# Expert 0 as the fixed first item: four weight chunks loaded during mixing, and row lists read without the table

## The chip, the core and the metric

The kernel runs on one core of a Trainium2 chip. The metric is the device time of one execution in microseconds (us). The core has five engines that run their own instruction streams and meet through semaphores: TensorE (PE; its weight loads are PEld), VectorE (DVE), ScalarE (ACT), GpSimd (POOL) and SyncE (SP). SP here only issues DMAs. DMAs issued by SP, ACT and POOL are carried out by the core's 16 DMA engines.

## The reference, cut to what matters

One step of a decoder layer for 1024 prompt tokens and 8 x 4 sample tokens, 1056 rows of 1024 numbers in all. A first part mixes tokens (input projection, a recurrent head group, a pooling group, output projection `w_out`, residual). The second part is a mixture of 32 experts, of which each row takes 4:

```
logits = hf @ w_router + b_router
top_val, top_idx = top_k(logits, 4);  probs = softmax(top_val)
# rows sorted by expert, for each expert e:
gu   = xs @ w_gu[e] + b_gu[e]               # 1024 -> 2048
gate = min(gu[:, :1024], 7);  up = clip(gu[:, 1024:], -7, 7)
act  = gate * sigmoid(1.702 * gate) * (up + 1)
out  = (act @ w_down[e] + b_down[e]) * prob  # 1024 -> 1024
y    = sum of out over the 4 experts of each row
```

Then a gated residual and a last RMSNorm. Everything is float32. The weights of one expert are 8 MB (`w_gu`) and 4 MB (`w_down`).

## The kernel before, in words

The program has three parts, one after the other, each a block with its own instruction stream for each engine; between two parts all engines meet at a barrier and the semaphores are cleared.

**Mixing** walks through 8 tiles of 128 prompt rows and a last tile of the 32 sample rows. For each tile it ends with the normed rows h2 stored to memory (`scratch["h2"]`), the router's top 4, and POOL's `list_slots`, which scatters (row, weight) entries into a list in memory, `scratch["slots"]`: each expert has its own fixed region of 12 x 128 slots, expert 0's begins at slot 0. After the last tile DVE turns the counts of the experts into a table of items (L1228 to L1272): im["m"] is the number of items of each expert, cum their running sum; every table row holds an item's class (0: up to 128 rows, 1 or 2: with a tail of 32 or 64 rows more, 3: idle), its expert and its first slot. SP stores the table (L329), waits for all stores, and mixing ends. `w_out` is a tile of mixing of 32 KB in each partition; it serves as a landing place for other weights first and is last read by the output projection of the sample rows (L498; semaphore `out_mm`).

**Experts** walks through the items in the table's order. An item's weights come in 12 chunks of 1 MB, `raw0` to `raw11` (0 to 7 of `w_gu`, 8 to 11 of `w_down`). A chunk is cut into two grains; there are 24 grains in an item. Each grain is split into a high part (`split_hi`, ACT, L1870) and a rest (`split_lo`, DVE, L1942), in a ring of eight buffers, and PE multiplies three times (high x high, high x rest, rest x high; L1782 to L1785 for up, L1717 to L1721 for down). The order of the up grains is by chunk for chunks 0 to 3 (two grains each), then the first halves of chunks 4 to 7, then their second halves. The rows of an item are fetched by POOL: lists `idx` (128 rows), `idx_t` (32 tail rows, four DMAs) and `idx_u` (64 tail rows, two DMAs) are read from `slots` at the item's first slot (`load_slots`, L1633 and L1636), then an indirect DMA gathers the rows into `xg` (L1641) and the tail's into `xg_t` (L1645). PE transposes xg in two halves (L1706), ACT and DVE split the halves (`rows_hi` L1874, `rows_lo` L1946). `sel` picks the expert's bias row from `bgu`, the split biases of all experts, and PE begins an item with bias matmuls (L1775).

What stands ahead of the loop over items sets the start. Everything waits for the table, which SP loads first (L1593):

- SP: the table, two loads of `b_gu` into the place of raw11 (L1595), then the wait, a register read of the first item's expert, and the 12 chunks in order; the last one waits until `bgu` is made.
- POOL: the wait, a register read of the first slot, the seven list DMAs, a wait for all of them, the two gathers, and, when these have landed, `rotate(0)`, which copies the lists and asks for those of item 1.
- ACT: bgu, the wait, the two halves of the rows, then grains 0 to 7. DVE: a memset and the mask `eye`, bgu, the wait, sel, the two halves, then the rests of grains 0 to 7.
- PE: the wait, the two transposes of the rows, then the loop, in which it reads the table three times before the first bias matmul.

In the loop SP reloads chunk c for the next item as soon as PE has used it (`reload`), and skips nothing in order: a chunk that isn't free holds back those behind it.

**Combination** adds the rest of the layer for each tile and stores the outputs.

Of the kernel before, what the change touches and what calls it, by code (L numbers as in the profile page):

```python
# [22 lines left out]
F32 = mybir.dt.float32  # L23
# [3 lines left out]
ALU = mybir.AluOpType  # L27
# [3 lines left out]
P = 128  # L31
D = 1024
KT = D // P
# [60 lines left out]
def mixing(nc, a, scratch, out, keep):  # L94
# [3 lines left out]
    with ExitStack() as ctx:  # L98
# [4 lines left out]

        w_in = sb("w_in", [P, KT, D_IN])
        w_out = sb("w_out", [P, KT, D])
# [131 lines left out]
        def _(sp):  # L237
# [84 lines left out]
            sp.dma_start(scratch["x1"][NTOK:NT, :].rearrange("r (k n) -> r k n", k=2), xr_s).then_inc(s["x1_out"], 16)  # L322
            sp.wait_ge(s["h2"], 2 * TILES + 2)
# [10 lines left out]
            sp.wait_ge(s["h2_out"], 16 * (TILES + 2))  # L334

# [541 lines left out]
        def _(dve):  # L877
# [354 lines left out]
            for c in range(1, -(-(NT - TAIL) // ITEM)):  # L1232
# [5 lines left out]
                dve.wait_ge(s["im0"], step)  # L1238
            dve.tensor_tensor_scan(im["cum"], ones[:, 0:E], im["m"], 0.0, ALU.mult, ALU.add).then_inc(s["im1"], 1)
# [238 lines left out]
def experts(nc, a, scratch, keep):  # L1478
# [7 lines left out]
    with ExitStack() as ctx:  # L1486
# [6 lines left out]
        raw = [sb(f"raw{c}", [P, 2, 1024]) for c in range(KT + DN)]  # L1493
# [98 lines left out]
        def _(sp):  # L1592
# [3 lines left out]
            sp.wait_ge(s["table"], 16)  # L1596
# [8 lines left out]
            e0 = field(sp, 0, 1, E - 1)  # L1605
            for c in range(KT + DN):
                if c == KT + DN - 1:
                    sp.wait_ge(s["bgu"], 1)
                load(e0, c)
# [18 lines left out]
        def _(pool):  # L1628
            pool.wait_ge(s["table"], 16)

# [7 lines left out]
            def gather(item):  # L1638
                pool.wait_ge(s["idx"], item * 112 + 112)
# [17 lines left out]

            load_slots(0)
            gather(0)
            gather_tail()  # L1660
            pool.dma_start(now[:, :], scratch["slots"][0:P, :]).then_inc(s["y_out"], 32)
            rotate(0)
# [27 lines left out]
            def foot(i):  # L1690
                with pool.If(field(pool, i + 1, 0, IDLE) == IDLE):
                    pool.wait_ge(s["y_out"], i * 32 + 64)
                    pool.wait_ge(s["idx"], i * 112 + 336)
# [5 lines left out]
        def _(pe):  # L1699
# [158 lines left out]
            pe.wait_ge(s["table"], 16)  # L1858
            for half in range(2):
                transpose_rows(0, half)  # L1860
            pe.wait_ge(s["bgu"], 1)
            per_class(pe, item, head, foot)

        @block.scalar
        def _(act):
# [61 lines left out]
            act.sem_inc(s["y_t"], 1)  # L1927
            act.wait_ge(s["b_in"], 32)
            act.wait_ge(s["b_zero"], 1)
            act.activation(bgu[:, :], raw[KT + DN - 1][:, :, :].rearrange("e u n -> e (u n)"), ACT.Copy).then_inc(s["bgu_hi"], 1)  # L1930
            act.wait_ge(s["table"], 16)
            for half in range(2):
                rows_hi(0, half)
            for q in range(RING):
                split_hi(0, q)
            per_class(act, item)

        @block.vector
        def _(dve):
# [52 lines left out]
            def select(item):  # L1992
                e = field(dve, item, 1, E - 1)
# [36 lines left out]
            dve.engine_nop().then_inc(s["eye"], 1)  # L2030
            dve.wait_ge(s["eye"], 1)
            dve.wait_ge(s["bgu_hi"], 1)
            dve.tensor_tensor(bgu[E:2 * E, :], raw[KT + DN - 1][E:2 * E, :, :].rearrange("e u n -> e (u n)"), bgu[E:2 * E, :].bitcast(F32), ALU.subtract).then_inc(s["bgu"], 1)
            dve.wait_ge(s["table"], 16)
            select(0)
            for half in range(2):
                rows_lo(0, half)
            for q in range(RING):
                split_lo(0, q)
# [159 lines left out]
```

## Time and profile before

| what | value |
|---|---|
| runs before | 2341.33, 2343.05, 2346.59 us; median 2343.05 |
| profiled execution | 2346.33 us by its own time, span of its trace 2344.3 us |
| mean granted clock of TensorE | 0.948 |
| PE busy | 2136.0 us, 91% of the span |
| DVE, ACT, POOL busy | 1602.0, 1262.3, 689.8 us |
| DMA | 554.04 MB, mean 236 GB/s |
| mixing, experts, combination | to about 718, to about 2270, to the end |

Times in rows are counted from the first instruction of the trace. A row of the timeline tells when an instruction began, how long it was busy and, in brackets, how long its engine had been idle before and what is inferred to have released it. "issue" means that no releaser is seen. "x8" counts instructions that were merged into a row. A DMA row of SP or POOL is the issue of the DMA; when the data have landed is another number. The granted clock is a share of TensorE's full 2.4 GHz: 0.50 stands for the lower level, 1.2 GHz. The busy share of an engine is a mean over parts with different limits, so the start of the expert part is read by itself.

### The profile page before, as it was taken

The page shows a single profiled execution, that of the slowest core. Times are in us where ns is not written, and L with a number is a line of the kernel's source. Part 1 is how long each engine was busy: PE and PEld are TensorE (multiplying, and loading weights), DVE is VectorE, ACT ScalarE, POOL GpSimd, SP SyncE. Part 2 cuts the span into 40 slices and gives each one's busy share as a digit, 9 for nine tenths or more (in the row PEclk, how much of TensorE's full clock was granted, in tenths as well). Part 3 has the DMA queues.
Part 4 walks back from the last instruction along what each step waited for, and adds up shares of the span by engine and source line. Part 5 has one row for each costly group of instructions (what it writes and reads, how often), then busy time and mean ns, then how long its engine had stood idle before and what let it go on. Part 6 is the DMA issues. An engine that isn't in the chain of part 4 may idle for free. (4 is left out here: it accounts for less than half of the span.)

```text
span 2344.3 us, 39306 instructions
## 1 busy us (share of the span) xinstructions
PE 2136.0 (91%) x12245; PEld 1551.7 (66%) x12246; DVE 1602.0 (68%) x2235; ACT 1262.3 (54%) x1670; POOL 689.8 (29%) x936
## 2 busy tenths in 40 slices
PE   6999999999772999999999999999999999999955
PEld 5767776667552676666676667767776676776632
DVE  3344454544454777778786769988897897997647
ACT  1233332333423566666684557767676676785532
POOL 2223424333423322222232323322232222333204
PEclk8999999999865999999999999999999999999975
DMA  9870011100216888778896779989898797997716
GB/s 373 299 240 12 25 36 36 36 34 0 89 60 248 297 283 318 279 265 326 295 325 231 250 256 380 364 324 334 287 383 279 282 388 281 370 363 287 242 31 244
DMA packets 147258, 554.04 MB, mean 236 GB/s; under 512 B 21056, under 2 KB 39757, under 8 KB 112837
## 3 DMA queue, kind: packets, MB, share of 16 engines
q1 hardware_dynamic: 122895, 501.02, 55.8%
q0 software_dynamic: 22480, 47.49, 9.0%
q10 hardware_dynamic: 1838, 4.93, 0.6%
q8 instruction: 28, 0.46, 0.1%
q14 instruction: 17, 0.14, 0.0%
HBM read 512.31 MB, written 41.25 MB: 236 GB/s over the span
## 5 line engine op out<-in xcount | busy, mean ns | idle before, releaser
L1942 DVE TENSOR_TENSOR lo<-raw,hi 128x1024 fp32r<-128x1024 f32 x800 | 930.5, 1219 | 171.8 <-ACT hi L1870 170.6
L1870 ACT ACTIVATE hi<-raw 128x1024 fp32r<-128x1024 f32 x800 | 791.4, 1049 | 100.0 <-PE pg L1785 90.6
L1782 PE MATMUL pg<-hi,xs 128*128 128x512 f32 x1056 | 424.5, 402 | 0.0
L1783 PE MATMUL pg<-lo,xs 128*128 128x512 f32 x1056 | 416.0, 394 | 0.0
L1785 PE MATMUL pg<-hi,xs 128*128 128x512 f32 x1056 | 332.4, 396 | 0.0
L1782 PEld LDWEIGHTS pg<-hi,xs 128*128 128x128 f32 x1056 | 198.8, 188 | 74.3 <-issue 16.6
L1717 PE MATMUL py<-hi,aT 128*128 128x512 f32 x528 | 221.2, 419 | 14.0 <-DVE lo L1942 9.1
L1785 PEld LDWEIGHTS pg<-hi,xs 128*128 128x128 f32 x1056 | 198.7, 188 | 48.0
L1783 PEld LDWEIGHTS pg<-lo,xs 128*128 128x128 f32 x1056 | 198.9, 188 | 43.9
L1718 PE MATMUL py<-lo,aT 128*128 128x512 f32 x528 | 210.2, 398 | 0.0
L370 PE MATMUL X<-hT,w_in 128*128 128x128 f32 x1536 | 189.7, 282 | 0.8 <-issue 0.8
L370 PEld LDWEIGHTS X<-hT,w_in 128*128 128x128 f32 x1536 | 184.8, 199 | 1.2 <-issue 1.2
L1721 PE MATMUL py<-hi,aT 128*128 128x512 f32 x528 | 177.9, 398 | 0.0
L1687 POOL DMA_INDIRECT moe_rows<-actm,now x33 | 75.4, 2284 | 332.2 <-ACT actm L1923 332.2
L1741 PE MATMUL py<-raw,xs_t 128*32 128x512 f32 (+1 forms) x1024 | 143.6, 594 | 0.0
L1717 PEld LDWEIGHTS py<-hi,aT 128*128 128x128 f32 x528 | 100.5, 190 | 54.0 <-issue 19.8
L1682 POOL DMA_INDIRECT moe_rows<-pair,now_u x16 | 23.5, 1470 | 339.3 <-ACT pair L1915 339.3
L487 PE MATMUL X<-w_out,mixT 128*128 128x512 f32 x256 | 113.6, 602 | 9.3 <-issue 5.9
L1721 PEld LDWEIGHTS py<-hi,aT 128*128 128x128 f32 x528 | 99.8, 189 | 24.5
L1718 PEld LDWEIGHTS py<-lo,aT 128*128 128x128 f32 x528 | 100.6, 190 | 18.9
L378 PE MATMUL X<-w_in,hT 128*128 128x512 f32 x256 | 112.0, 595 | 0.0
L1741 PEld LDWEIGHTS py<-raw,xs_t 128*32 128x32 f32 (+1 forms) x1024 | 41.8, 116 | 90.4 <-issue 84.5
(376 smaller groups left out, 2822.0 us busy)
## 6 DMA issues: line engine op xcount, KB each, us to landing
raw<-in_w_gu SPq DMA_DIRECT2D x268, 1024.0 KB, 9.9
raw<-in_w_down SPq DMA_DIRECT2D x132, 1024.0 KB, 8.2
w_out<-in_w_ada SPq DMA_DIRECT2D x10, 2048.0 KB
w_in<-in_w_in SPq DMA_DIRECT2D x5, 2048.0 KB, 19.4
moe_rows<-small SPq DMA_DIRECT2D x9, 512.0 KB, 9.3
w_in<-in_w_ada SPq DMA_DIRECT2D x2, 2048.0 KB
xr<-in_x_prompt SPq DMA_DIRECT2D x8, 512.0 KB, 3.7
w_out<-in_w_out SPq DMA_DIRECT2D x1, 4096.0 KB, 13.8
```

The costliest lines, as they stand in the source:

```text
L370: last = pe.matmul(bank[:, m * T:(m + 1) * T], w_in[:, kt, first + m * P:first + (m + 1) * P], hT[:, kt * T:(kt + 1) * T], start=(kt == 0) ...
L378: last = pe.matmul(bank[0:T, :], hT[:, kt * T:(kt + 1) * T], w_in[:, kt, first:first + HW], start=(kt == 0), stop=(kt == KT - 1))
L487: last = pe.matmul(bank[0:T, :], mixT[:, kt * T:(kt + 1) * T], w_out[:, kt, n * 512:(n + 1) * 512], start=(kt == 0), stop=(kt == KT - 1))
L1717: pe.matmul(py[n][:, :], aT[:, kt, 0, :], hi[q % RING][:, n, :], start=(kt == 0), stop=False)
L1718: pe.matmul(py[n][:, :], aT[:, kt, 0, :], lo[q % RING][:, n, :], start=False, stop=False)
L1721: return pe.matmul(py[n][:, :], aT[:, kt, 1, :], hi[(GU + kt) % RING][:, n, :], start=False, stop=(kt == KT - 1))
L1741: last = pe.matmul(py[u][g * T:(g + 1) * T, :], xs_t[:, kt * T:(kt + 1) * T], raw[kt][:, part(T, u), g * W:(g + 1) * W], start=False, stop ...
L1782: pe.matmul(pg[u][b][:, :], xs[:, kt, 0, :], wh[:, u, :], start=False, stop=False)
L1783: pe.matmul(pg[u][b][:, :], xs[:, kt, 0, :], wl[:, u, :], start=False, stop=False)
L1785: last = pe.matmul(pg[u][b][:, :], xs[:, kt, 1, :], wh[:, u, :], start=False, stop=(kt == KT - 1))
L1870: act.activation(hi[q % RING][:, :, :], grain(q % GRAINS), ACT.Copy).then_inc(s["hi"], 1)
L1942: dve.tensor_tensor(lo[q % RING][:, :, :], grain(q % GRAINS), hi[q % RING][:, :, :].bitcast(F32), ALU.subtract).then_inc(s["lo"], 1)
```

## The change

`w_out` becomes a tile that lives through all parts, and the tiles raw0 to raw3 of the experts are views of it. In mixing, SP loads the first four chunks of expert 0 into it as soon as the sample's output projection has read it, between the store of the sample's x1 rows and that of its h2 rows; the end of mixing waits for these four loads too. The number of items of expert 0 is at least one (a max on its column), so that the first item is always expert 0's, and its first slot is 0.

In the experts' part nothing ahead of the loop needs the table any more. SP marks raw0 to raw3 as landed, waits until both gathers have landed, and then loads chunks 4 to 11 of expert 0. POOL reads idx and idx_u at slot 0 at once, gathers as soon as idx has come, then the tail; the four idx_t DMAs follow. ACT and DVE split grains 0 to 3 first, then the biases, then the rows, then grains 4 to 7. Every engine waits for the table just before the loop.

```
--- before.py
+++ after.py
+        w_out = keep["w_out"]
-        w_out = sb("w_out", [P, KT, D])
...
             sp.dma_start(scratch["x1"][NTOK:NT, :].rearrange("r (k n) -> r k n", k=2), xr_s).then_inc(s["x1_out"], 16)
+            sp.wait_ge(s["out_mm"], 2 * TILES + 2)
+            for c in range(KT // 2):
+                sp.dma_start(w_out[:, 2 * c:2 * c + 2, :].rearrange("p u n -> p (u n)"), a["w_gu"][0, 0, c * P:(c + 1) * P, :]).then_inc(s["first_in"], 16)
             sp.wait_ge(s["h2"], 2 * TILES + 2)
...
             sp.wait_ge(s["h2_out"], 16 * (TILES + 2))
+            sp.wait_ge(s["first_in"], 16 * (KT // 2))
...
+            dve.tensor_scalar(im["m"][:, 0:1], im["m"][:, 0:1], 1.0, None, ALU.max).then_inc(s["im0"], 1)
+            dve.wait_ge(s["im0"], step + 1)
             dve.tensor_tensor_scan(im["cum"], ones[:, 0:E], im["m"], 0.0, ALU.mult, ALU.add).then_inc(s["im1"], 1)
...
-        raw = [sb(f"raw{c}", [P, 2, 1024]) for c in range(KT + DN)]
+        raw = [keep["w_out"][:, 2 * c:2 * c + 2, :] for c in range(KT // 2)] + [sb(f"raw{c}", [P, 2, 1024]) for c in range(KT // 2, KT + DN)]
...
-            sp.wait_ge(s["table"], 16)
+            for c in range(KT // 2):
+                sp.sem_inc(s[f"raw{c}"], 16)
...
-            e0 = field(sp, 0, 1, E - 1)
-            for c in range(KT + DN):
+            sp.wait_ge(s["xg"], 16)
+            sp.wait_ge(s["xg_t"], 16)
+            for c in range(KT // 2, KT + DN):
                 if c == KT + DN - 1:
                     sp.wait_ge(s["bgu"], 1)
-                load(e0, c)
+                load(0, c)
+            sp.wait_ge(s["table"], 16)
...
-            pool.wait_ge(s["table"], 16)
...
-            load_slots(0)
-            gather(0)
+            pool.dma_start(idx[:, :], scratch["slots"][0:P, :]).then_inc(s["first_idx"], 16)
+            for g in range(P // TAIL):
+                pool.dma_start(idx_u[g * TAIL:(g + 1) * TAIL, :], scratch["slots"][P:P + TAIL, :]).then_inc(s["first_idx_u"], 16)
+            pool.wait_ge(s["first_idx"], 16)
+            pool.indirect_dma_start(xg[:, :], None, scratch["h2"][:, :],
+                                    bass.IndirectOffsetOnAxis(ap=idx[:, 0:1], axis=0)).then_inc(s["xg"], 16)
+            pool.wait_ge(s["first_idx_u"], 16 * (P // TAIL))
             gather_tail()
+            for g in range(P // TAILS[0]):
+                pool.dma_start(idx_t[g * TAILS[0]:(g + 1) * TAILS[0], :], scratch["slots"][P:P + TAILS[0], :]).then_inc(s["first_idx_t"], 16)
             pool.dma_start(now[:, :], scratch["slots"][0:P, :]).then_inc(s["y_out"], 32)
+            pool.wait_ge(s["table"], 16)
+            pool.wait_ge(s["first_idx_t"], 16 * (P // TAILS[0]))
             rotate(0)
...
+            for q in range(4):
+                split_hi(0, q)
             act.wait_ge(s["b_in"], 32)
             act.wait_ge(s["b_zero"], 1)
             act.activation(bgu[:, :], raw[KT + DN - 1][:, :, :].rearrange("e u n -> e (u n)"), ACT.Copy).then_inc(s["bgu_hi"], 1)
-            act.wait_ge(s["table"], 16)
             for half in range(2):
                 rows_hi(0, half)
-            for q in range(RING):
+            for q in range(4, RING):
                 split_hi(0, q)
+            act.wait_ge(s["table"], 16)
```

PE's wait for the table moves behind the two transposes, and DVE's stream changes as ACT's does (four `split_lo` ahead of bgu, four behind the rows, the wait last); the counts of the list semaphore `idx` in the loop are lower by 112, because the first lists have semaphores of their own. In combination nothing changes.

Three places in the instruction streams, of the kernel before and after. First SP, from the end of mixing to the first loads of the experts. Before:

```order
L322 DMA x_rows<-w_in 64x1x512
L324 DMA h_rows<-w_in 64x1x512
L327 DMA out_S_s<-w_in 128x4x128 x8
L329 DMA item_table<-tab_f 74x3
L98 UNCONDITIONAL_BRANCH
L1591 UNCONDITIONAL_BRANCH
L1593 DMA table<-item_table 1x222
L1595 DMA raw<-in_b_gu 32x2048 x2
L1529 TENSOR_LOAD table
L1529 ISA x2
L1603 ISA
L1603 DMA raw<-in_w_gu 128x2048
```

After:

```order
L322 DMA x_rows<-w_in 64x1x512
L325 DMA w_out<-in_w_gu 128x2048 x4
L327 DMA h_rows<-w_in 64x1x512
L330 DMA out_S_s<-w_in 128x4x128 x8
L332 DMA item_table<-tab_f 74x3
L98 UNCONDITIONAL_BRANCH
L1597 UNCONDITIONAL_BRANCH
L1599 DMA table<-item_table 1x222
L1601 DMA raw<-in_b_gu 32x2048 x2
L1610 DMA raw<-in_w_gu 128x2048 x4
L1610 DMA raw<-in_w_down 128x2x1024 x4
```

Four of the twelve loads have moved ahead of the h2 store in mixing, and the register read of the table (TENSOR_LOAD) no longer stands before the other eight.

Second POOL, at the start of the experts' part. Before:

```order
L1633 ISA
L1633 DMA idx<-slots 128x3
L1636 ISA
L1636 DMA idx_t<-slots 32x3 x4
L1636 DMA idx_u<-slots 64x3 x2
L1641 DMA xg<-h_rows,idx 128x1024
L1645 DMA xg_t<-h_rows,idx_u 64x1024
L1661 DMA now<-slots 128x3
L1652 COPY nxt<-idx 128x3
```

After:

```order
L1666 DMA idx<-slots 128x3
L1668 DMA idx_u<-slots 64x3 x2
L1670 DMA xg<-h_rows,idx 128x1024
L1653 DMA xg_t<-h_rows,idx_u 64x1024
L1675 DMA idx_t<-slots 32x3 x4
L1676 DMA now<-slots 128x3
L1660 COPY nxt<-idx 128x3
L1661 COPY nxt_t<-idx_t 128x3
L1662 COPY nxt_u<-idx_u 128x3
L1535 TENSOR_LOAD table
```

The four idx_t loads have moved behind both gathers, and the table is first read after the copies.

Third DVE, at the same place. Before:

```order
L2026 MEMSET raw 64x2048
L2028 COPY eye<-ident 32x32 x2
L2029 MEMSET eye 64x32
L2030 ISA
L2033 TENSOR_TENSOR bgu<-raw,bgu 32x2048
L1529 TENSOR_LOAD table
L1529 ISA x2
L1994 ISA
L1994 COPY sel<-eye 128x128
L1946 TENSOR_TENSOR xs<-pt,xs 128x4x128 x2
L1942 TENSOR_TENSOR lo<-raw,hi 128x1024 x8
```

After:

```order
L2046 MEMSET raw 64x2048
L2048 COPY eye<-ident 32x32 x2
L2049 MEMSET eye 64x32
L2050 ISA
L1961 TENSOR_TENSOR lo<-w_out,hi 128x1024 x4
L2055 TENSOR_TENSOR bgu<-raw,bgu 32x2048
L2014 CAST sel<-eye 128x128
L1965 TENSOR_TENSOR xs<-pt,xs 128x4x128 x2
L1961 TENSOR_TENSOR lo<-w_out,hi 128x1024 x4
```

Four of the eight rests (lo) now stand ahead of bgu and of the split of the gathered rows (xs).

## Rows read from the trace of the kernel before

**Rows 1.** Windows: stretch, us, busy time of PE, PEld, DVE, ACT, POOL, clock, DMA share, GB/s.

```profile
680.00:700.00 20.00, 14.54 (x80) 13.18 (x79) 13.20 (x47) 1.44 (x3) 3.83 (x4) 0.50 0.21 59
...
718.00:749.00 31.00, 3.10 (x10) 2.24 (x11) 8.05 (x11) 5.99 (x7) 8.33 (x16) 0.50 0.93 347
...
1000.00:1200.00 200.00, 197.03 (x1137) 140.80 (x1137) 160.93 (x172) 133.43 (x166) 54.34 (x71) 1.00 0.83 298
```

**Rows 2.** Timeline of the gap: start, duration, engine, line, operation, count [idle <-releaser].

```profile
718.23 0.24 SPq L1593 DMA_DIRECT2D table<-item_table  x1
...
718.51 0.78 SPq L1595 DMA_DIRECT2D raw<-in_b_gu  x2
...
718.95 1.76 DVE L2026 MEMSET raw<- 64x2048 f32 x1 [0.59 <-issue]
...
720.45 4.24 SPq L1603 DMA_DIRECT2D raw<-in_w_gu  x8
...
721.00 0.60 POOL L1633 DMA_DIRECT2D idx<-slots  x1 [9.03 <-issue]
...
721.14 0.09 DVE L2029 MEMSET eye<- 64x32 f32 x1
...
724.77 2.28 DVE L2033 TENSOR_TENSOR bgu<-raw,bgu 32x2048 fp32r<-32x2048 f32 x1 [3.54 <-ACT bgu L1930]
...
727.08 0.23 DVE L1994 CAST sel<-eye 128x128 fp32r x1
...
732.70 1.03 POOL L1641 DMA_INDIRECT xg<-h_rows,idx  x1 [7.90 <-DMA idx_u<-slots]
...
741.80 1.09 PE L1706 MATMUL pt<-ident,xg 128*128 128x128 f32 x4 [39.63 <-DMA xg<-h_rows,idx]
...
743.62 0.69 DVE L1946 TENSOR_TENSOR xs<-pt,xs 128x512 fp32r<-128x512 f32 x1 [16.31 <-ACT xs L1874]
...
746.01 7.67 ACT L1870 ACTIVATE hi<-raw 128x1024 fp32r<-128x1024 f32 x8
...
747.10 9.17 DVE L1942 TENSOR_TENSOR lo<-raw,hi 128x1024 fp32r<-128x1024 f32 x8 [0.25 <-ACT hi L1870]
...
748.10 1.21 PE L1775 MATMUL pg<-bgu,sel 128*128 128x512 f32 x2 [2.62 <-issue]
```

**Rows 3.** By line, L1633, L1641, L1645: issue ns min/median/max, then time to landing.

```profile
L1633 POOL DMA_DIRECT2D idx<-slots x35: 557/592/603, 721.0 to 2217.9; - x35
...
DMA to landing us min/median/max: 1.9/5.0/5.6
...
L1641 POOL DMA_INDIRECT xg<-h_rows,idx x34: 999/1087/2074, 732.7 to 2204.0; - x34
...
DMA to landing us min/median/max: 4.7/5.8/9.7
...
L1645 POOL DMA_INDIRECT xg_t<-h_rows,idx_u x34: 935/1058/1311, 734.0 to 2210.9; - x34
...
DMA to landing us min/median/max: 3.6/8.1/11.4
```

**Rows 4.** Timeline of PE in the first item, then all bias matmuls by line L1775.

```profile
762.59 0.40 PE L1782 MATMUL pg<-hi,xs 128*128 128x512 f32 x1
...
763.99 0.40 PE L1782 MATMUL pg<-hi,xs 128*128 128x512 f32 x1
...
787.12 0.71 PE L1717 MATMUL py<-hi,aT 128*128 128x512 f32 x1 [4.49 <-DVE lo L1942]
...
791.57 0.39 PE L1717 MATMUL py<-hi,aT 128*128 128x512 f32 x1
...
L1775 PE MATMUL pg<-bgu,sel x132: 390/394/787, 748.1 to 2197.4; 128*128 128x512 f32 x132
```

**Rows 5.** Timeline of SP near the end of mixing.

```profile
676.56 0.70 SPq L322 DMA_DIRECT2D x_rows<-w_in  x1
...
695.90 5.12 SPq L327 DMA_DIRECT2D out_S_s<-w_in  x8
```

More of the change, by code:

```diff
@@ L1638, in gather @@
             def gather(item):
-                pool.wait_ge(s["idx"], item * 112 + 112)
+                pool.wait_ge(s["idx"], item * 112)
                 pool.sem_inc(s["met"], 1)
@@ L1692, in foot @@
                     pool.wait_ge(s["y_out"], i * 32 + 64)
-                    pool.wait_ge(s["idx"], i * 112 + 336)
+                    pool.wait_ge(s["idx"], i * 112 + 224)
                     pool.sem_inc(s["met"], 1)
@@ L1856, in foot @@
                     last.then_inc(s[f"y_mm{n}"], 1)
-            pe.wait_ge(s["table"], 16)
             for half in range(2):
@@ L1861, in _ @@
             pe.wait_ge(s["bgu"], 1)
+            pe.wait_ge(s["table"], 16)
             per_class(pe, item, head, foot)
@@ L1990, in act_lo, with select @@
                                   aT[:, b * 4:b * 4 + 4, 0, :].bitcast(F32), ALU.subtract).then_inc(s["alo"], 1)
-            def select(item):
-                e = field(dve, item, 1, E - 1)
+            def select(item, e=None):
+                if e is None:
+                    e = field(dve, item, 1, E - 1)
                 dve.tensor_copy(sel[:, :].unsqueeze(1), eye[:, bass.ds(e, 1)].unsqueeze(2).broadcast_to([P, 1, P])).then_inc(s["sel"], 1)
@@ L2030, in _ @@
             dve.engine_nop().then_inc(s["eye"], 1)
+            for q in range(4):
+                split_lo(0, q)
             dve.wait_ge(s["eye"], 1)
@@ L2033, in _ @@
             dve.tensor_tensor(bgu[E:2 * E, :], raw[KT + DN - 1][E:2 * E, :, :].rearrange("e u n -> e (u n)"), bgu[E:2 * E, :].bitcast(F32), ALU.subtract).then_inc(s["bgu"], 1)
-            dve.wait_ge(s["table"], 16)
-            select(0)
+            select(0, 0)
             for half in range(2):
                 rows_lo(0, half)
-            for q in range(RING):
+            for q in range(4, RING):
                 split_lo(0, q)
+            dve.wait_ge(s["table"], 16)
             per_class(dve, item, head, foot)
@@ L2172, in build @@
             "ident": ctx.enter_context(nc.sbuf_tensor("ident", [P, P], F32)),
+            "w_out": ctx.enter_context(nc.sbuf_tensor("w_out", [P, KT, D], F32)),
         }
```

## The prediction

> **What bounds the kernel now.** I read the windows by stage first [rows 1]. In the middle of the expert part TensorE (PE) is busy 197.03 of 200 us at granted clock 1.00: there PE sets the time, and the stage moves as a whole with its first matmul. Between the two parts, 718 to 749, PE is busy 3.10 of 31 us, while the DMA engines are at 0.93 and 347 GB/s. In 680 to 700 they are at 0.21. So a load that stands at the front of the expert part has free room 40 us earlier.
>
> Then I read the timeline of the gap [rows 2], backwards from the first bias matmul at 748.10. It follows the transposes of the gathered rows, and these begin at 741.80, when the gather xg lands (39.63 us idle before it, released by that DMA). POOL issued the gather at 732.70, after 7.90 us of waiting for its row lists; the first list went out at 721.00, behind the load of the table that began at 718.23. SP put 12 MB of weights into the queues from 720.45 on. So the lists and the rows travel beside the weights: the gather took 741.8 - 732.7 = 9.1 us, near the 9.7 at the top of its line, where the middle is 5.8 and the least 4.7 [rows 3].
>
> **The change part by part.** The profiled execution took 2346.33 us by its own time, 3.28 above the median 2343.05 of the three runs. I make the sum against the former and take 3.28 off at the end.
>
> *Table wait and lists.* POOL's first list now goes out when the part starts, 718.3 (SP's first instruction there is at 718.23), instead of 721.00. Only one list DMA and two of the 64-row list stand ahead of the gather, where there were seven DMAs. Issuing them takes 0.6 + 2 x 0.52 = 1.6 us, to 719.9. A list lands 1.9 to 5.6 us after its issue [rows 3]; nothing but the table and 0.5 MB of biases is in the queues now, so I take 2.5, near the least: the gather starts at 720.8. Its landing lies between 4.7 and 9.7 us; I take 4.9, again near the least, since the weights wait: 725.7. Bounds: 718.3 + 1.9 + 4.7 = 724.9 at best, 718.3 + 5.6 + 9.7 = 733.6 at worst.
>
> *Splitting four grains first.* ACT and DVE now split grains 0 to 3 (chunks 0 and 1) ahead of the biases. ACT needs 4 x 7.67/8 = 3.8 us and then, for bgu with twice the columns, 1.9: from 719.4, when SP has issued its three loads, to 725.1. DVE is free at 721.2 (the memset of 1.76 from 718.95, the copies, the last ending at 721.23), then 4 x 9.17/8 = 4.6 us of subtractions, 2.28 for bgu and 0.2 to 0.3 for sel: 728.4 [rows 2]. The split of the gathered rows needs DVE. In the kernel before, DVE lay idle there; now it is what ends last.
>
> *Which of the two chains is late.* The rows want 1.2 us of transposes and 0.6 of ACT between their landing and DVE: 741.8 to 743.62 is 1.8 us. So a landing up to 726.6 is hidden by DVE's 728.4; mine at 725.7 is. From DVE's first row subtraction to the bias matmul it was 748.10 - 743.62 = 4.48 us [rows 2] (second transposes, their split, PE's three reads of the table, which are still there). Bias now at 728.4 + 4.5 = 732.9: **15.2 us earlier**.
>
> *Chunks 2 and 3* (grains 4 to 7) are split behind the rows, on ACT and DVE, as all eight were before. PE took (762.59 - 748.10)/8 = 1.8 us for a grain there [rows 2, 4], DVE 1.15: hidden. If it were not, the price would be DVE's four subtractions, 4.6 us.
>
> *Chunks 4 to 11 behind the gathers.* SP loads them only when xg and xg_t have landed. xg_t goes out at about 722.3 and takes 3.6 to 11.4 us [rows 3]: start at 726 to 734. At the 347 GB/s of [rows 1] a chunk of 1.05 MB takes 3.0 us, so with 2 us until the first bytes chunk 4 lands at 731 to 739 and chunk 7 at 740 to 748. Grain 8, the first of chunk 4, began at 762.59 [rows 4]; 15.2 earlier is 747.4, and less 2.3 for its splitting 745.1. Chunk 7 is due three grains later, at 763.99 - 762.59 = 1.4 us each: 749.3. Both fit, at the late end barely. Queued behind them on SP are the loads for item 1, first asked for when grain 7 is done, at 747; they begin when chunk 11 has landed, 12 us after chunk 7, at 752 to 760. Item 1 begins one item of 45.3 us after item 0 [rows 4], at 778, so 18 us are left for its first chunks. Cost taken: 0.
>
> *The early load.* Four loads of 1 MB go out behind the x1 store at 676.56, whose rows need the sample's output projection, so their wait is already met. They are 12 us of transfer, done by about 690, before the eight state stores from 695.90 on [rows 5]; what else is queued behind them on SP, the h2 store, is waited for only at the end of mixing. DVE and PE there work on what lies in SBUF. Cost 0; without that cover at most 4 x 3.0 = 12 us, if all of it came on top of the end of mixing.
>
> *The table.* One DVE instruction more, max on a column, in the chain that ends mixing. The nearest rows are 0.09 us for a small memset and 0.23 for a copy of 128 columns [rows 2]; with the hand-over I take 0.2. If expert 0 had no row, it would cost an idle item: with 132/4 = 33 items of (2197.4 - 748.1)/32 = 45.3 us each [rows 4] that would be +45. From the reference on its inputs, expert 0 gets 79 of the 4224 choices, so the max changes nothing.
>
> Sum: -15.2 + 0.2 = -15.0; 2346.33 - 15.0 = 2331.3 for such an execution, 2328.0 at the median.
>
> *Code behind a branch.* PE stood still for 4.49 us before 787.12 [rows 4], said to wait for lo L1942; that subtraction had ended long before, and it is the first time that PE jumps from an item's class into the common end of the item. The 2.62 us before the first bias also have no releaser ("issue", [rows 2]). I leave both as they are, and keep plus and minus 4.5 in the range.
> The Trainium skill, "Runtime: NRT & Kernel Launch", section "Instruction fetch mechanics", says that a taken branch whose target isn't in the fetched window makes the sequencer fetch that block by DMA before it goes on. The 4.49 us among saturated DMA agree; by that rule the branches ahead of the first bias, which now fall into the burst of chunks 4 to 11, could cost such a wait as well, which is the second rival below.
>
> **The rivals.**
> 1. *The gather becomes what ends last.* For it: POOL's issue of this gather varies from 1.0 to 2.1 us [rows 3], and it now runs beside DVE's memset and subtractions, where DVE was idle before. If POOL's first list waits out the memset (to 720.7, 2.4 later) and the gather one subtraction of 1.15, the rows land at 729.3, 2.7 beyond the cover: gain 12.3, 2330.7. If the landing is at its worst, 733.6, it is 7.0 beyond: gain 8.0, 2335.1. Against it: the weights are out of the queues.
> The Trainium skill, "SBUF — State Buffer", box 'The "DVE blocks DMA" trap (SWDGE)', states that GpSimd can't write descriptors while some VectorE instructions hold a port that the two share. Of this case's rows the spread 1.0 to 2.1 is consistent with it, no more; by the rule the first of the two times above would come out.
> 2. *PE waits for code* before its first bias: one more 4.5 us, gain 10.5, 2332.5. Against it: the same branches stood in saturated DMA before and took 2.62.
> 3. *Item 0 waits for its late chunks, and the gain is used up.* Chunk 11 is due for grain 22, two grains after the one of 787.12, at 791.57 - 15.2 - 2.3 = 774 [rows 4]. The eight chunks are 8.4 MB; begun at 726, they come late under 8.4/48 = 175 GB/s, and about 2343 is where this has eaten the 15 us.
> 4. *Slower*, by the same place: under 8.4 MB/(789 - 726 us) = 133 GB/s the first item loses more than the start gains; at 100 GB/s chunk 11 lands at 810, 36 us late, net +21: 2364. For it only that the loads now have a wait ahead that they hadn't; against it the 347 GB/s of the same stretch.
> That the change doesn't do what it says would be the empty expert above; its chance lies in case 4.
>
> **How the numbers follow.** Forecast, gains of 12 to 18 us (2325 to 2331): 0.76. Rivals 1 and 2, gains of 5 to 12: 0.13. A gain beyond 18, if the stall of 4.49 shrinks too: 0.03. Rival 3: 0.05. Rival 4: 0.03. 0.2% is 4.7 us here, about what a measurement of this kernel can tell from no change. Faster 0.76 + 0.13 + 0.03 = 0.92, same 0.05, slower 0.03. The range: 15.0 + 4.5 of gain less a little for rounding of runs (they spread over 5 us) gives 2322 below; rival 1 at its worst gives 2336 above.
>
> **What would show it.** The first list on POOL at 718.3 and the gather at about 721, landing by 726; DVE's sel at 728, the row subtraction right behind it; the first bias matmul near 733, and from there the same intervals as before, with no wait for lo in grains 8 to 15 of item 0. In 677 to 690 the DMA share should rise, and mixing end where it did, to 0.2 us. The last bias matmul, at 2197.4 before, should stand near 2182. It is wrong if the bias comes early and item 0 or 1 has new waits, if the state stores or the table come later, or if the first gather still takes 9 us.

## The result, and the profile after

The changed kernel takes 2329.92 us (median of five runs, 2329.63 to 2332.89), the kernel before 2343.82 on the same chip (2341.33 to 2348.94): ratio 0.9936, 95% interval 0.9925 to 0.9948. That is 13.9 us faster. The forecast was 2328.0 with a range of 2322 to 2336. The profiled execution of after took 2329.92 us by its own time, with a span of 2328.3; before it was 2346.33 and 2344.3.

The windows of after, in the columns of [rows 1]:

```profile
680.00:700.00 20.00, 14.89 (x80) 13.53 (x80) 13.43 (x45) 1.47 (x4) 3.83 (x4) 0.50 0.66 251
718.00:749.00 31.00, 16.14 (x58) 12.53 (x59) 22.34 (x23) 19.05 (x20) 15.02 (x24) 0.64 0.68 251
1000.00:1200.00 200.00, 195.92 (x1102) 144.22 (x1103) 164.22 (x181) 136.35 (x172) 54.35 (x75) 1.00 0.85 309
```

The DMA share at the end of mixing went from 0.21 to 0.66, and PE's busy time between the parts from 3.10 to 16.14 us. The middle of the expert part is as it was.

SP's timeline across the end of mixing, which answers [rows 5]:

```profile
677.27 0.70 SPq L322 DMA_DIRECT2D x_rows<-w_in  x1
678.02 2.28 SPq L325 DMA_DIRECT2D w_out<-in_w_gu  x4
...
696.62 5.10 SPq L330 DMA_DIRECT2D out_S_s<-w_in  x8
...
719.00 0.25 SPq L1599 DMA_DIRECT2D table<-item_table  x1
```

From the x1 store to the state stores it is 19.35 us, 19.34 before; from there to the load of the table 22.38, 22.33 before [rows 2, 5]. So the four early loads and the added max cost 0.06 us together. All times after are 0.7 later only because this execution reached the x1 store 0.71 later, before anything of the change runs. I therefore count from SP's load of the table, 718.23 before and 719.00 after.

The gap, answering [rows 2], in the same columns:

```profile
719.50 0.60 POOL L1666 DMA_DIRECT2D idx<-slots  x1 [6.76 <-POOLq L86]
...
720.17 3.89 ACT L1887 ACTIVATE hi<-w_out 128x1024 fp32r<-128x1024 f32 x4 [15.89 <-SPq L1603]
...
722.03 4.63 DVE L1961 TENSOR_TENSOR lo<-w_out,hi 128x1024 fp32r<-128x1024 f32 x4
...
723.99 1.33 POOL L1670 DMA_INDIRECT xg<-h_rows,idx  x1 [2.76 <-DMA idx<-slots]
725.62 1.85 POOL L1653 DMA_INDIRECT xg_t<-h_rows,idx_u  x1 [0.30 <-issue]
726.70 2.28 DVE L2055 TENSOR_TENSOR bgu<-raw,bgu 32x2048 fp32r<-32x2048 f32 x1
...
728.73 1.12 PE L1723 MATMUL pt<-ident,xg 128*128 128x128 f32 x4 [25.83 <-DMA xg<-h_rows,idx]
729.01 0.23 DVE L2014 CAST sel<-eye 128x128 fp32r<-128x128 f32 x1
...
730.51 0.69 DVE L1965 TENSOR_TENSOR xs<-pt,xs 128x512 fp32r<-128x512 f32 x1 [1.27 <-ACT xs L1891]
730.57 1.97 SPq L1610 DMA_DIRECT2D raw<-in_w_gu  x4
...
735.10 1.22 PE L1792 MATMUL pg<-bgu,sel 128*128 128x512 f32 x2 [2.72 <-issue]
```

The bracket of DVE's xs row is the one to read: DVE was done with sel at 729.24 and then idle 1.27 us for ACT's half of the rows. So the landing of the rows ends last here, not DVE. The first bias stands 16.10 us after the load of the table; before it was 29.87. That is 13.77 earlier.

PE in items 0 and 1, and all bias matmuls by line, answering [rows 4]:

```profile
749.60 0.39 PE L1799 MATMUL pg<-hi,xs 128*128 128x512 f32 x1
...
773.10 0.49 PE L1734 MATMUL py<-hi,aT 128*128 128x512 f32 x1 [3.46 <-DVE lo L1961]
...
828.70 0.66 PE L1734 MATMUL py<-hi,aT 128*128 128x512 f32 x1 [3.50 <-issue]
...
L1792 PE MATMUL pg<-bgu,sel x132: 390/394/791, 735.1 to 2182.0; 128*128 128x512 f32 x132
```

Bias to bias, item 0 takes 45.24 us (46.27 before): its stall is 3.46 where it was 4.49. Item 1 takes 55.59 (56.98): its stall, at 828.70, is 3.50 where it was 3.98, and I have no row for the other 0.9. From the third item to the last the two executions run in step to 0.1 us. Together: 13.77 at the start, 1.03 and 1.39 in the first two items, less the 0.77 of the later start, is 15.42; the last item's first bias is 15.43 earlier. The start is the part that the experiments below explain; the lengths of items 0 and 1 scatter between runs by as much as these 2.4 us, so they are not shown to come from the change.

### The profile page after: what moved, and what is told of

Read it like the earlier page. It is cut to its first block and busy times, and to the rows that moved or that the text cites. A ratio compares the mean times of both kernels' runs of the same rounds, so it can differ in the third digit from the quotient of the medians.

```text
span 2328.3 us, 39269 instructions
## 1 busy us (share of the span) xinstructions
PE 2132.0 (92%) x12245; PEld 1549.5 (67%) x12246; DVE 1601.2 (69%) x2236; ACT 1262.3 (54%) x1670; POOL 690.8 (30%) x936
## 5 line engine op out<-in xcount | busy, mean ns | idle before, releaser
L1961 DVE TENSOR_TENSOR lo<-raw,hi 128x1024 fp32r<-128x1024 f32 x528 | 620.6, 1221 | 115.3 <-ACT hi L1887 114.2
L1887 ACT ACTIVATE hi<-raw 128x1024 fp32r<-128x1024 f32 x528 | 531.7, 1051 | 94.2 <-PE pg L1802 93.4
L1961 DVE TENSOR_TENSOR lo<-w_out,hi 128x1024 fp32r<-128x1024 f32 x272 | 312.4, 1219 | 57.8 <-ACT hi L1887 57.7
L1887 ACT ACTIVATE hi<-w_out 128x1024 fp32r<-128x1024 f32 x272 | 261.9, 1046 | 22.7 <-SPq L1603 15.9
L1734 PE MATMUL py<-hi,aT 128*128 128x512 f32 x528 | 220.6, 418 | 12.5 <-ACT aT L1899 4.9
```

The costliest lines, as they stand in the source:

```text
L1734: pe.matmul(py[n][:, :], aT[:, kt, 0, :], hi[q % RING][:, n, :], start=(kt == 0), stop=False)
L1887: act.activation(hi[q % RING][:, :, :], grain(q % GRAINS), ACT.Copy).then_inc(s["hi"], 1)
L1961: dve.tensor_tensor(lo[q % RING][:, :, :], grain(q % GRAINS), hi[q % RING][:, :, :].bitcast(F32), ALU.subtract).then_inc(s["lo"], 1)
```

## The experiments

Times in the text are counted from SP's load of the table, except where they are rows. "Item 0" and "item 1" are the times from one item's first bias to the next's.

| run | first bias | item 0 | item 1 | median us | ratio to before, interval |
|---|---|---|---|---|---|
| before | 29.87 | 46.27 | 56.98 | 2343.8 | |
| after | 16.10 | 45.24 | 55.59 | 2329.9 | 0.9936, 0.9925 to 0.9948 |
| e1_rush | 20.40 | 45.40 | 57.18 | 2333.95 | 0.9947, 0.9931 to 0.9964 |
| e2_nopreload | 16.42 | 55.98 | 57.15 | 2342.39 | 0.9986, 0.9975 to 0.9996 |
| e3_tablefirst | 16.10 | 45.87 | 57.88 | 2331.86 | 0.9942, 0.9925 to 0.9958 |
| e4_defer | 19.91 | 58.37 | 55.65 | 2347.92 | 1.0009, 1.0000 to 1.0019 |
| e5_rowsfirst | 16.30 | 45.63 | 54.79 | 2329.58 | 0.9943, 0.9927 to 0.9960 |
| e6_biaslate | 21.54 | 44.83 | 56.58 | 2332.91 (one execution) | |
| e8_lists_order | 14.02 | 46.68 | 55.49 | 2317.16 | 0.9887, 0.9870 to 0.9903 |
| e9_shift | 16.03 | 46.08 | 55.16 | 2331.23 | 0.9945, 0.9931 to 0.9959 |
| e10_order | 17.21 | 46.29 | 54.69 | 2330.77 | 0.9941, 0.9927 to 0.9954 |
| e11_place | 16.09 | 45.48 | 55.30 | 2312.54 | 0.9862, 0.9845 to 0.9878 |
| e12_before_place | 29.66 | 44.88 | 55.00 | 2327.47 | 0.9921, 0.9906 to 0.9935 |

Item 1 differs by 2.3 us between after and e3_tablefirst, which have the same code and places from the first bias on, and items 0 and 1 together by 3.4 between before and e12_before_place, where the moved tiles explain about 1.5. So only larger differences are read from these two columns.

**Which of the parts brings the gain.** e1_rush takes the two waits out, so that chunks 4 to 11 are issued at once:

```diff
-            sp.wait_ge(s["xg"], 16)
-            sp.wait_ge(s["xg_t"], 16)
             for c in range(KT // 2, KT + DN):
```

> The changed kernel, but SP loads chunks 4 to 11 of item 0 at once instead of behind the two gathers; the four early chunks and the lists without the table stay. Measure: from SP's table load to the first bias matmul, 29.9 us before the change and 16.1 after. Theory Q (the gain is that the lists and the gather no longer share the queues with weights): the gather's landing goes back from 4.7 to about 9 us and the lists' stays at 4.5 to 5.5, so the first bias comes 4 to 6 us later, at 20 to 22, and the time rises by 3 to 6 us. Rival E (the gain is the four chunks loaded early, 4 MB less in the queues and four grains already split): first bias within 1 us of 16.1, time unchanged.

The first bias comes at 20.40, 4.3 later. POOL and PE in its timeline:

```profile
724.26 1.04 POOL L1668 DMA_INDIRECT xg<-h_rows,idx  x1 [3.05 <-DMA idx<-slots]
...
733.03 1.12 PE L1721 MATMUL pt<-ident,xg 128*128 128x128 f32 x4 [30.23 <-DMA xg<-h_rows,idx]
```

The list lands nearly as in after, but the gather takes 8.8 us to land instead of 4.7, about the 9.1 of the kernel before [rows 2]. The weights in the queues do this. Even so the run is 11.9 us below the kernel before on its own chip (2345.84): its list still goes out ahead of the weights, the gather begins 5.27 us after the load of the table where it was 14.47, and the first chunks are there.

e2_nopreload keeps the list and the waits, and puts all twelve chunks behind the gathers. ACT and DVE get back the order of before, which by itself costs nothing (e5_rowsfirst below):

```diff
-            for c in range(KT // 2):
-                sp.dma_start(w_out[...], a["w_gu"][0, 0, ...]).then_inc(s["first_in"], 16)
...
-            for c in range(KT // 2, KT + DN):
+            for c in range(KT + DN):
```

> The changed kernel without the early load: all twelve chunks of expert 0 are loaded behind the gathers, and ACT and DVE split rows and biases first, as before the change. Theory Q: first bias at 16 as in the changed kernel (gather undisturbed), but grain 0 has to wait for chunk 0 (load from 11.6, landing near 16.5, split by 19), and grains 8 to 11 for chunks 4 to 7 at 2.6 us each; item 0 is 4 to 7 us longer, so the early load is worth 4 to 7 of the 14 us. Rival E: without the early load nearly all is lost, 12 us or more, back at the time before within 3 us.

The first bias is early (16.42), and item 0 is 10.7 us longer. ACT's splits and, later, PE:

```profile
734.32 2.00 ACT L1881 ACTIVATE hi<-w_out 128x1024 fp32r<-128x1024 f32 x2 [1.56 <-DMA w_out<-in_w_gu]
...
737.07 2.00 ACT L1881 ACTIVATE hi<-w_out 128x1024 fp32r<-128x1024 f32 x2 [0.75 <-DMA w_out<-in_w_gu]
...
744.09 2.01 ACT L1881 ACTIVATE hi<-w_out 128x1024 fp32r<-128x1024 f32 x2 [1.96 <-DMA w_out<-in_w_gu]
...
759.48 0.50 PE L1793 MATMUL pg<-hi,xs 128*128 128x512 f32 x1 [2.46 <-DVE lo L1953]
```

The pairs of grains wait for their chunks and come 2.8 to 4.0 us apart; PE needs 2.8 us for a pair (1.40 a grain). So nearly all of the gain is lost: 2342.39 is 3.5 us below the kernel before on this chip. An early start without weights only moves the wait into the item. I expected item 0 to be 4 to 7 us longer; the rival, that nearly all is lost, came.

e4_defer is the other half: the kernel before, with nothing but the two waits ahead of its twelve loads.

```diff
             e0 = field(sp, 0, 1, E - 1)
+            sp.wait_ge(s["xg"], 16)
+            sp.wait_ge(s["xg_t"], 16)
             for c in range(KT + DN):
```

> The kernel before the change with one edit: SP loads the twelve chunks of item 0 only when both gathers have landed; table wait, seven lists and the order of splits are as before. Theory Q: lists land by about 8.5 after SP's table load, rows by 13 to 14, first bias near 20 instead of 29.9; then grain 0 waits for chunk 0 until about 22, and item 0 runs at the pace of its loads: 4 to 6 us faster than before in all. Rival E: the loads only begin later, so the time is as before or up to 10 us longer.

I expected 4 to 6 us from it and missed: the bias comes 10.0 earlier, item 0 is 12.1 longer, and the time is the same. So deferral alone gives nothing, lists and early load without deferral give 11.9 us (e1_rush), and deferral adds 2 to 4 to them: the load at the end of mixing is what the first grains live on while the rest waits for the rows. What the lists are worth alone was not taken out. e2_nopreload and e4_defer, which both defer and load nothing early, differ mainly by them, with 2342.39 against 2347.92.

**What sets the start inside the part.** e3_tablefirst gives POOL the wait for the table back, ahead of its first list:

```diff
+            pool.wait_ge(s["table"], 16)
             pool.dma_start(idx[:, :], scratch["slots"][0:P, :])...
```

> The changed kernel, but POOL waits for the item table before its first list. Theory Q: the table lands about 2 us after its load, so the first list goes out 1.5 to 2 us later and lands no later for the queues being emptier; first bias 1 to 2 us later than 16.1, time up by 1 to 2 us. Rival T (the wait for the table is what held the start back): 4 us or more lost.

It costs nothing at the start, where 1 to 2 us were expected: the list goes out 1.0 later, but the gather follows its issue by 3.57 us instead of 4.49. So something that precedes the list in the queues holds it up. e6_biaslate moves that: SP loads the 0.5 MB of biases only when the rows have landed.

```diff
-            for half in range(2):
-                sp.dma_start(raw[KT + DN - 1][...], a["b_gu"][0]).then_inc(s["b_in"], 16)
...
+            sp.wait_ge(s["xg"], 16)
+            for half in range(2):
+                sp.dma_start(raw[KT + DN - 1][...], a["b_gu"][0]).then_inc(s["b_in"], 16)
```

> The changed kernel, but SP loads the two b_gu blocks (0.5 MB) only when the gather has landed. Theory B (POOL's first list lands 4.5 us after its issue because it shares the queues with b_gu, issued just before it): the list lands 2 to 2.5 us after its issue, the gather starts 3 us after SP's table load instead of 5.0, rows at 7 to 8 instead of 9.7; the biases now end last, first bias near 17. Rival L (a list of 128 short rows takes 4.5 us by itself): gather still at 5.0, rows at 9.7, first bias at 19 or more.

POOL's list and gather, and ACT's bgu, in its timeline:

```profile
716.55 0.60 POOL L1667 DMA_DIRECT2D idx<-slots  x1 [6.75 <-POOLq L86]
...
718.77 1.04 POOL L1671 DMA_INDIRECT xg<-h_rows,idx  x1 [0.50 <-DMA idx<-slots]
...
728.55 1.91 ACT L1950 ACTIVATE bgu<-raw 128x2048 fp32r<-128x2048 f32 x1 [8.28 <-DMA raw<-in_b_gu]
```

The gather starts 2.2 us after the list instead of 4.5: the biases are what delays the list. As a version it starts later, where I had expected about 17: the biases now share the queues with chunks 4 to 11, land at 12.5, and the bias is at 21.54.

e5_rowsfirst puts ACT and DVE back into the order of before, rows first, then all eight grains:

```diff
-            for q in range(4):
-                split_lo(0, q)
             dve.wait_ge(s["eye"], 1)
...
-            for q in range(4, RING):
+            for q in range(RING):
                 split_lo(0, q)
```

> The changed kernel with the order of ACT and DVE as before the change: biases, rows, then all eight grains; nothing is split ahead of the rows. Theory Q (the rows' landing ends last; DVE waits 1.3 us for them, so its early subtractions only fill idle time): first bias 16.1 us after SP's table load, as now, grain 0 at its old place, time the same within 1 us. Rival D (the prediction's term: DVE ends last, and 4.6 us of its early subtractions stand ahead of the rows): first bias 1 us or more earlier, at 15 or less. Rival S (the early splits feed PE): PE waits for lo in grains 0 to 7, 2 to 4 us longer.

The same time, with the bias at 16.30. In its timeline:

```profile
723.18 1.04 POOL L1670 DMA_INDIRECT xg<-h_rows,idx  x1 [2.86 <-DMA idx<-slots]
724.53 0.93 POOL L1653 DMA_INDIRECT xg_t<-h_rows,idx_u  x1 [0.30 <-issue]
...
729.82 0.69 DVE L1963 TENSOR_TENSOR xs<-pt,xs 128x512 fp32r<-128x512 f32 x1 [2.50 <-ACT xs L1891]
```

DVE waits 2.50 us for the rows here; the early splits of after only fill that time. So DVE does not set the start. POOL's two issues take 1.04 and 0.93 us beside an idle DVE, 1.33 and 1.85 beside DVE's subtractions in after; the rows land 4.7 to 4.9 us after the issue in both.
The Trainium skill, "SBUF — State Buffer", box 'The "DVE blocks DMA" trap (SWDGE)', says that GpSimd's descriptor writing is held up while some VectorE instructions hold a shared port. These two pairs agree with it, at 0.3 and 0.9 us. Others do not: beside the same subtractions the issue of xg took 1.04 us in e1_rush and that of xg_t 1.05 in e6_biaslate. So the runs leave it open, and nothing later depends on it.

**The stall before grain 20.** e7_quiet holds back the reloads for the next item until grain 21 of 24 is used, so that the queues are quieter where PE first jumps to the end of an item:

```diff
                 if c < KT:
-                    wait_used(sp, i, FREED[c] - 1)
+                    wait_used(sp, i, GU + 5)
```

> The changed kernel, but SP asks for an item's next weights only when grain 21 of 24 is done, so that the DMA queues are nearly empty when PE jumps from the class's code to the end of the item (ahead of grain 20). The kernel is starved from item to item, 2.8 to 3.5 ms in all; looked at are only PE's idle times before grain 20 of items 0 and 1 (4.49 and 3.98 us before the change, 3.46 and 3.50 after). Theory C (PE waits for its code, fetched by a DMA that shares the queues with weights): under 2 us in both. Rival J (the jump and its register work take that time): 3 us or more in both, as with full queues.

The whole is much slower, as it must be (2646.13 us, one execution; PE waits for lo at the start of every item). The stall itself, by PE's timeline:

```profile
773.46 0.50 PE L1734 MATMUL py<-hi,aT 128*128 128x512 f32 x1 [1.86 <-DVE lo L1961]
784.38 0.79 PE L1799 MATMUL pg<-hi,xs 128*128 128x512 f32 x1 [4.59 <-DVE lo L1961]
```

1.86 us here and 2.23 in item 1. Before, after and the eleven other variants all have more: 3.46 to 4.57 in item 0 and 2.63 to 5.30 in item 1 (before 4.49 and 3.98, after 3.46 and 3.50, e9_shift, with the instructions of after, 4.26 and 3.16). So the stall is shorter with quiet queues, but its difference between before and after is within its scatter. The lo that the row names had been ready for 8 us when the stall began, in before, after and here.

The DMA queues of the trace show what PE waits for. In after's stall, 769.6 to 773.1 (packets, MB, share):

```profile
q1 hardware_dynamic: 196, 1.45, 98.8%
q8 instruction: 1, 0.02, 1.9%
```

In all 28 stalls, those of items 0 and 1 in fourteen runs, PE goes on 1.51 to 1.61 us after a 16 KB packet of this instruction queue has ended. Beside the weights that packet begins 0.06 to 2.81 us after PE has run dry; in e7_quiet it begins 0.46 and 1.57 us before. No packet of q8 comes after item 1, and no later item has the stall.
The Trainium skill, "Runtime: NRT & Kernel Launch", section "Instruction fetch mechanics", says that a taken branch out of the fetched window waits for a DMA fetch of its target; these packets agree with it.

**A version of my own, and a surprise.** e8_lists_order issues the two lists at the end of mixing, into tiles that are kept for the whole program, lets ACT and DVE take half 0 of the rows before bgu, and drops PE's own wait for bgu; the four early loads are counted on the semaphore of the state stores:

```diff
+            "idx": ctx.enter_context(nc.sbuf_tensor("idx", [P, 3], I32)),
+            "idx_u": ctx.enter_context(nc.sbuf_tensor("idx_u", [P, 3], I32)),
...
             pool.wait_ge(s["listed"], 64 * (TILES + 1))
+            pool.dma_start(keep["idx"][:, :], scratch["slots"][0:P, :])...
...
-            pe.wait_ge(s["bgu"], 1)
             pe.wait_ge(s["table"], 16)
```

> The changed kernel with more: POOL issues the lists idx and idx_u at the end of mixing, when its last slot entries have landed, into tiles that live on, so that the gather is its first instruction in the experts; ACT splits grains 0 to 2, then the first half of the rows, then bgu; DVE subtracts grains 0 and 1, the first half, grain 2, bgu, the second half; PE no longer waits for bgu before it reads the table (it still waits for sel, which follows bgu on DVE). Theory Q: gather at 0.6 instead of 5.0 after SP's table load, rows at 5.5 to 6.5, first bias at 11.5 to 13 instead of 16.1, time 3 to 4.5 us below that of the change. Rival M (POOL's list issue delays the end of mixing by as much as it saves): SP's table load 1.5 us or more later and the time within 1.5 us of the change.

The bias comes 2.1 us sooner after the load of the table, but that load itself stood 8.4 later in the profiled execution (727.41; all other runs have it between 716.05 and 721.13); some of it is the time between the table's store and its load, 6.6 us instead of 4.56, where POOL now issues the lists. The rest stays open. Yet the kernel is 12.8 us below the change. All of that and more comes from the items: each is 0.1 to 0.8 us shorter (37.59 to 36.84, 50.48 to 49.84), 16.8 us from the third to the last. The edit had also moved raw4 to raw11, hi, lo, bgu and sel by 64 bytes in SBUF, since idx and idx_u now stood ahead of them.

e9_shift was to test that with two unused tiles ahead of raw4 and xg_t:

```diff
+        shift = sb("shift", [P, 6], I32)
         raw = [keep["w_out"]...
...
+        refit = sb("refit", [P, 10], I32)
         xg_t = sb("xg_t", [TAIL, D])
```

> The changed kernel with an unused 24-byte tile ahead of raw4, so that raw4 to raw11, hi, lo, table, bgu, eye, sel and the small lists lie 24 bytes higher, and an unused 40-byte tile ahead of xg_t, so that xs and aT keep their places to a multiple of 64 bytes. No instruction is changed. It asks why every item is 0.6 to 0.8 us shorter in the run with the lists issued in mixing (matmuls 0.227 us apart there, 0.233 in the changed kernel). Theory A (the place of hi and lo in SBUF): items 50.47 and 37.59 us long become about 49.8 and 36.8, the first bias stays 16.1 us after SP's table load, and the time is 17 to 19 us below the changed kernel's 2329.9: 2311 to 2313. Rival I (the place of the code, or the later start that lists and order bring): items as in the changed kernel to 0.1 us, 2329 to 2331 us.

The tiles did move, though not as the expectation of e11_place has it: in the program built from this kernel each small tile takes a multiple of 32 bytes, so raw4 to raw11, hi, lo, bgu and sel lie 32 bytes higher than in after, and xg_t, xs and aT 96. The items are at most 0.1 us shorter (50.36 instead of 50.46, 37.50 instead of 37.58), 0.9 us from the third to the last, where the other runs at the old places agree to 0.2. So this move, which takes hi and lo the other way against xs and aT than e8_lists_order does, gives next to nothing, and the time is 2331.23.

e10_order has the second half of e8_lists_order's edit, without the lists:

```diff
-            for q in range(4):
-                split_hi(0, q)
+            for q in range(3):
+                split_hi(0, q)
+            rows_hi(0, 0)
             act.wait_ge(s["b_in"], 32)
...
-            pe.wait_ge(s["bgu"], 1)
```

> The changed kernel with only the order of the last run: ACT and VectorE split three (two) chunks, then take half 0 of the rows, then b_gu and half 1; TensorE no longer waits for bgu by itself. The lists are issued where the changed kernel issues them. Theory A (place in SBUF makes the items shorter): items as in the changed kernel to 0.1 us; with the rows landing 9.7 us after SP's table load, ACT's bgu comes behind half 0 and the first bias at 16.0 to 17.5 us, time 2329 to 2332. Rival I (code one instruction shorter on TensorE, or engines in another order): items 0.6 to 0.8 us shorter, 2311 to 2315.

Items as in after to 0.05 us from the third on, 2330.77: neither the order nor PE's shorter code shortens them. The bias, 17.21, is within the 16.0 to 17.5 expected.

e11_place moves two declarations of after and no instruction:

```diff
+        idx = sb("idx", [P, 3], I32)
+        idx_u = sb("idx_u", [P, 3], I32)
         raw = [keep["w_out"]...
...
-        idx = sb("idx", [P, 3], I32)
...
-        idx_u = sb("idx_u", [P, 3], I32)
```

> The changed kernel with two declarations moved: the two small lists idx and idx_u are declared ahead of raw4, so that raw4 to raw11, hi, lo, table, bgu, eye and sel lie 64 bytes higher (the allocator rounds each small tile to 32), and everything from nxt_u on, xs and aT among it, where it was; the same places as in the run with the lists issued in mixing. No instruction changes. (The run called shift before it turned out to have moved nothing: a tile that is never used is given no room.) Theory A (the place of hi, lo and raw against that of the other tiles makes the matmuls 0.227 instead of 0.233 us apart): items of 50.47 and 37.59 us become 49.8 and 36.8; the first bias stays at 16.1 us from SP's table load; the time is 17 to 19 us below 2329.9: 2311 to 2314. Rival I (the numbers of the semaphores, the shape of POOL's or SP's code, or the later start): items as in the changed kernel to 0.1 us, 2329 to 2332 us.

2312.54, 17.4 us below the change, as expected, with the start where it was (16.09) and items of 49.77 and 36.82 us. PE by line (busy, mean ns of one, idle before), after first:

```profile
L1799 PE MATMUL pg<-hi,xs 128*128 128x512 f32 x1056 | 424.5, 402 | 0.0
L1800 PE MATMUL pg<-lo,xs 128*128 128x512 f32 x1056 | 416.0, 394 | 0.0
L1802 PE MATMUL pg<-hi,xs 128*128 128x512 f32 x1056 | 332.3, 396 | 0.0
```

and e11_place:

```profile
L1799 PE MATMUL pg<-hi,xs 128*128 128x512 f32 x1056 | 417.6, 395 | 0.0
L1800 PE MATMUL pg<-lo,xs 128*128 128x512 f32 x1056 | 412.4, 391 | 0.0
L1802 PE MATMUL pg<-hi,xs 128*128 128x512 f32 x1056 | 325.9, 390 | 0.0
```

Each matmul is 3 to 7 ns shorter, at granted clock 1.00 in both. The durations overlap; the starts show the pace: in after one grain's six matmuls follow each other in 1.40 us, 0.233 a matmul; in e11_place in 1.37, 0.228.

```profile
1499.71 0.40 PE L1799 MATMUL pg<-hi,xs 128*128 128x512 f32 x1
...
1501.11 0.40 PE L1799 MATMUL pg<-hi,xs 128*128 128x512 f32 x1
```

```profile
1480.34 0.39 PE L1799 MATMUL pg<-hi,xs 128*128 128x512 f32 x1
...
1481.71 0.39 PE L1799 MATMUL pg<-hi,xs 128*128 128x512 f32 x1
```

e12_before_place makes the same move in the kernel before:

```diff
+        idx = sb("idx", [P, 3], I32)
+        idx_u = sb("idx_u", [P, 3], I32)
         raw = [sb(f"raw{c}", [P, 2, 1024]) for c in range(KT + DN)]
...
-        idx = sb("idx", [P, 3], I32)
...
-        idx_u = sb("idx_u", [P, 3], I32)
```

> The kernel before, with the same two declarations moved (idx and idx_u ahead of raw0), so that raw, hi, lo, table, bgu, eye and sel lie 64 bytes higher; no instruction changes. Theory A (the move is worth the same whatever the start, and the change is worth the same at either place): items of 50.5 and 37.6 us become 49.8 and 36.8, the first bias stays 29.9 us after SP's table load, and the time is 17.4 us below 2343.8 as it was for the changed kernel: 2325 to 2329; the changed kernel at the same place, 2312.5, is then 14 us below that, as it is at the old place. Rival X (the move helps only together with w_out's new place in SBUF, which the changed kernel brought): items as before to 0.1 us, 2342 to 2346.

2327.47, with items of 49.77 and 36.82 us. So the move does not need the change. The change is worth 13.9 us at the old place; at the new it is 14.9 by the two medians (2327.5 to 2312.5, on two chips), and 12.6 if each run is set against the kernel before on its own chip (19.2 and 31.9 below it). Both together, e11_place, are the best version: 0.9862 of before.

## Why the prediction was right, step by step

- *PE sets the time, and the stage moves as a whole.* Right. From the third item on all 30 intervals are those of before to 0.1 us; the early start is given back nowhere.
- *Table wait and lists.* Two times off. The list went out at 0.50 instead of 0.1, and it took 4.5 us to land where I took 2.5, "near the least". My reason was that only the table and 0.5 MB of biases were in the queues; e6_biaslate shows that just these biases cost 2.3 of it. The gather began at 5.0 instead of 2.6. Its landing, 4.9 taken, took 4.7. The rows came at 9.7 instead of 7.5.
- *Splitting four grains first.* The end of DVE's chain was forecast for 10.2 after the load of the table (728.4) and measured at 10.24.
- *Which chain is late.* Wrong. The cover of 1.8 us between the landing and DVE was enough for a landing at 8.4 (726.6), not for 9.7. DVE waited 1.27 us, and with DVE's splits out of the way (e5_rowsfirst) the bias was no earlier. Rival 1 had the right chain, with other causes: POOL did not wait for the memset, and its issue lost 0.3 us, not 1.15. From DVE's first subtraction on, 4.48 was taken and 4.59 measured.
- So the start gained 13.8 us where 15.2 were forecast; of the 1.4 missing, 1.27 is DVE's wait for the rows.
- *Chunks 2 to 11, early load, table.* Right. PE waits for no lo in grains 0 to 15 of item 0, the state stores keep their time to 0.01 us, and mixing's end to 0.05. e2_nopreload shows what chunks 0 to 3 cost without their early load (10.7 us), a case that rivals 3 and 4 did not price: with four chunks more in the row behind the gathers PE waits in the up grains.
- *Code behind a branch.* I left the stall of 4.49 as it was. It became 3.46, the least of the thirteen runs that reload as usual (up to 4.57; 4.26 in e9_shift, with the same instructions), so its fall is not shown to be the change's. That PE waits for code there is borne out by the packets of q8. Rival 2, one more such wait ahead of the bias, did not come: 2.72 us there, 2.62 before, and no instruction packet falls into either.

The mechanism of the gain was right. The term that was mis-sized is the landing of list and rows, and with it the chain that ends last. The start gained 13.8 us, and the medians differ by 13.9. That is 1.1 less than the forecast 15.0, and the median before lay 0.8 higher than the one that I started from: together the 1.9 by which the forecast was low. The two profiled executions differ by more, 16.4 us, and that is chance as far as the runs show: that of before lay 2.5 above its median, with first two items that were 2.4 longer.

## What to carry to other kernels

Where one stage is bound by one engine from its first instruction, look for what its first operands stand behind in the queues: send the small loads on the path out first, load ahead what the engine will use meanwhile, and move the bulk that isn't needed yet behind both. Here the first two gave 11.9 of the 13.9 us, and the third alone gave nothing. A small load's landing is priced by what is issued just ahead of it, half a megabyte included, not by the least of its line. When a variant with unchanged instructions gets faster everywhere, compare the addresses of its tiles before explaining it by the edit.

## What was not expected of the hardware

- Moving the streamed operands and the tiles around them by 64 bytes, with xs and aT left where they were, made matmuls of 512 columns start 0.228 instead of 0.233 us apart at the same granted clock. It is worth 17.4 us in the changed kernel and 16 to 19 in the one before (2327.47 against 2343.8 and 2346.7), more than the change itself. Which tile's place does it, and against which other, was not separated; the other move of the same tiles, in e9_shift, gave 0.9 us.
- A list of 1.5 KB took 2.2 us to the next issue with only the table's load ahead of it and 4.5 behind 0.5 MB; a gather of 0.5 MB took 4.5 to 6.1 us when the weights waited and 8.6 to 9.1 beside them.
- PE's first jump into the common end of an item stalls it 1.9 to 5.3 us, and the stall ends 1.5 to 1.6 us after a 16 KB packet of an instruction queue, in all 28 cases.
